# Less descriptor space in on-chip memory, and three more slots in the ring of weight tiles

**Profiler page.** One profiled execution on the slowest core, in us unless ns is written; L12 is line 12 of the kernel. 1 busy time (PEld: TensorE's weight loads), 2 busy tenths in 40 slices (PEclk: granted clock), 3 DMA queues, 4 the chain that ended last, 5 costly groups with the idle time before them and its releaser, 6 DMA issues.

```text
span 698.7 us, 8209 instructions; the slowest of 8 cores (691.9 to 698.7 us)
## 1 busy us (share of the span) xinstructions
PE 633.5 (91%) x2804; PEld 429.5 (61%) x2804; DVE 562.3 (80%) x721; ACT 485.7 (70%) x660; POOL 91.2 (13%) x78
## 2 busy tenths in 40 slices
PE   4989999999999989997999999999998886878786
PEld 3978877777657566655666666666655553434343
DVE  3985558974396886897999999999997887778776
ACT  5855343344555878785989888889877776666664
POOL 3581000051166530002000000000000000000000
PEclk9998999999999998999999999999999999999999
DMA  8999444655658899999999999999999999999994
GB/s 220 298 317 323 146 133 126 186 164 178 189 193 257 251 314 341 302 326 342 313 343 331 326 334 325 336 338 317 338 329 329 339 307 343 334 319 342 317 340 163
DMA packets 60643, 198.57 MB, mean 284 GB/s; under 512 B 6918, under 2 KB 13846, under 8 KB 60536
## 3 DMA queue, kind: packets, MB, share of 16 engines
q1 hardware_dynamic: 60042, 196.47, 86.2%
q0 software_dynamic: 560, 1.58, 1.4%
HBM read 197.46 MB, written 0.57 MB: 283 GB/s over the span
## 4 chain that ended last, share of the span: by engine, by line
PE 36%; DVE 25%; DMA 23%; ACT 5%; issue 5%; POOL 3%; SPq 2%; ACTq 0%; POOLq 0%
DVE w_lo L946 20%; DMA w_raw<-in_w_down 16%; PE bank L1160 9%; PE bank L1162 9%; PE bank L1161 9%; DMA w_raw<-in_w_up 5%; ACT w_hi L723 4%; POOL x_sum L649 2%; DVE conv L1125 2%; DMA x_raw<-in_xT 2%; PE bank L1166 2%; SPq L568 1%; PE bank L1350 1%; PE bank L1332 1%; PE bank L1167 1%
## 5 line engine op out<-in xcount | busy, mean ns | idle before, releaser
L946 DVE TENSOR_TENSOR w_lo<-w_raw,w_hi 128x1024 fp32r<-128x1024 f32 (+1 forms) x367 | 438.8, 1224 | 87.4 <-ACT w_hi L723 86.2
L723 ACT ACTIVATE w_hi<-w_raw 128x1024 fp32r<-128x1024 f32 (+1 forms) x369 | 374.4, 1044 | 109.8 <-PE bank L1162 54.2
L1160 PE MATMUL bank<-w_hi,acts_hi 128*128 128x512 f32 (+2 forms) x304 | 120.4, 396 | 3.8 <-DVE w_lo L946 3.8
L1162 PE MATMUL bank<-w_hi,acts_lo 128*128 128x512 f32 (+2 forms) x304 | 117.0, 385 | 0.0
L1161 PE MATMUL bank<-w_lo,acts_hi 128*128 128x512 f32 (+2 forms) x304 | 116.9, 385 | 0.0
L1166 PE MATMUL bank<-w_hi,gated 128*128 128x512 f32 x176 | 78.6, 447 | 27.8 <-DVE w_lo L946 26.6
L1160 PE MATMUL bank<-w_hi,x_stack 128*66 128x512 f32 x176 | 71.4, 406 | 4.4 <-DVE w_lo L946 3.9
L1166 PE MATMUL bank<-w_hi,x_stack 128*128 128x512 f32 x176 | 73.7, 419 | 0.9 <-DVE w_lo L946 0.8
L1166 PEld LDWEIGHTS bank<-w_hi,gated 128*128 128x128 f32 x176 | 33.2, 189 | 64.3 <-DVE w_lo L946 46.6
L1167 PE MATMUL bank<-w_lo,x_stack 128*128 128x512 f32 x176 | 70.0, 398 | 0.0
L1162 PE MATMUL bank<-w_hi,x_lo 128*66 128x512 f32 x176 | 69.8, 397 | 0.0
(11 more groups left out here) (183 smaller groups left out, 618.0 us busy)
## 6 DMA issues: line engine op xcount, KB each, us to landing
w_raw<-in_w_up SPq DMA_DIRECT2D x176, 512.0 KB, 18.4
w_raw<-in_w_down SPq DMA_DIRECT2D x87, 512.0 KB, 19.1
w_raw<-in_w_in SPq DMA_DIRECT2D x64, 512.0 KB, 7.5
w_raw<-in_w_out SPq DMA_DIRECT2D x32, 512.0 KB, 9.5
x_raw<-in_xT SPq DMA_DIRECT2D x7, 512.0 KB, 12.0
w_raw<-in_w_ckv SPq DMA_DIRECT2D x8, 328.0 KB, 12.4
resid<-in_xq POOLq DMA_DIRECT2D x1, 528.0 KB, 10.3
x_raw<-in_xT SPq DMA_DIRECT2D x2, 256.0 KB, 5.1
```

The lines of the kernel that those rows point to most:

```text
L723: ins = nc.scalar.activation(dst, src, ACT.Copy, scale=scale)
L946: v.tensor_tensor(w_lo[slot][:, :, 0:m], w_raw[slot][:, :, 0:m], wide(w_hi[:, i % HI_RING, :, 0:m]), ALU.subtract).then_inc(lo_ready, 1)
L1160: nc.tensor.matmul(o, l_hi, r_hi, start=start, stop=False)
L1162: return nc.tensor.matmul(o, l_lo, r_hi, start=False, stop=stop)
```

**Timings so far.**

- time, three runs: 699.16, 712.14 and 722.92 us (median 712.14 us)
- span of the profiled execution, slowest core: 698.7 us
- spans of the eight cores: 691.9 to 698.7 us
- busy: TensorE, VectorE, ScalarE, GpSimd: 91%, 80%, 70%, 13%
- HBM read, written: 197.46 MB, 0.57 MB
- transfers issued by SyncE (q1): share of the 16 DMA engines: 86.2%
- transfers issued by GpSimd (q0): packets, MB, share: 560, 1.58 MB, 1.4%
- w_in, w_up, w_down tile: median from issue to landing: 7.5, 18.4, 19.1 us

**Computes.**

```python
h = rms_norm(x, norm1_g); proj = h @ w_in        # 2048 x 4936, split into three head groups
oa = diff_attention(...)                         # 4 heads, dense, chunk-causal
ob = sliding_window_attention(...)               # 8 heads, window 128, learned sinks
oc = dsa_attention(...)                          # 4 heads, top-128 keys of an indexer
x = x + concatenate([oa, ob, oc]) @ w_out        # 2048 x 2048
h = rms_norm(x, norm2_g)
g, u = split(h @ w_up)                           # 2048 x 11264
g = causal_dwconv(g, conv_w, conv_b)             # width 3
x = x + (gelu(g) * u) @ w_down                   # 5632 x 2048
```

**Patch.** The kernel's memory plan ends 12 KB later in each partition, and the line `ring = (nc.sbuf_usable_end - at) // TILE`, which is unchanged, gives 19 slots in place of 16. All instructions, their sizes and their order on each engine stay; the slots that the tiles are assigned to, and with them the waits ahead of the loads, follow from the ring.

```diff
-    nc = bacc.Bacc("TRN2", target_bir_lowering=False, num_devices=CORES)
+    nc = bacc.Bacc("TRN2", target_bir_lowering=False, num_devices=CORES, dynamic_dma_scratch_size=4096)
```

**Forecast.** The weight stream was taken as the bound from 250 us, with TensorE the limit between 125 and 175 us. 712.1 - 4.8 = 707.3 us, less if cores disturb each other little; predicted 706 us, range 692 to 717 us.

**After the run.** New time over old: 0.9924, so faster.

The changed kernel took 694.95 us as the median of four runs (694.13 to 717.42 us); the kernel before, with one more run beside it, 705.88 us (699.16 to 722.92 us). Both medians contain executions in which some cores were disturbed; the ratio leaves those out and is 0.9924, 95% interval 0.9907 to 0.9941, which of the 699.4 us that are left before (699.16 and 699.63 us) is a gain of 5.3 us (4.1 to 6.5 us). As a plain difference of means, 699.4 less 694.7 us (694.13, 694.87 and 695.03 us), it is 4.7 us.

The account below looks back on a forecast made before the run.

Parts of the forecast that it names:

- The size of the gain: Whole stream: three more slots move 3 x 524,288 bytes = 1.57 MB before 250 us; at 330 GB/s, 4.8 us gained.
- The absolute time: Whole kernel: 712.1 - 4.8 = 707.3 us, less if cores disturb each other little, as in the 698.7 us execution; predicted 706 us.
- The smaller descriptor space should touch only the transfers that GpSimd issues.: GpSimd-issued transfers: only these should be touched, 1.4% of the DMA time, all small and early.
- The slower rival, fewer weight transfers in flight, 759 us: From 250 us on: 145 MB move at 298 GB/s, 487 in place of 440 us; slower by over 2%, chance 0.06.
- When the head start is made: Before 250 us, in idle DMA time while TensorE is the limit; 125 to 175 us has DMA 0.55 busy, 177 GB/s.
- From there to the end the DMA engines stay saturated, so the head start should be kept.: From 250 us to the end: DMA engines stay busy, so the 1.57 MB moved earlier, worth 4.8 us, should be kept.

**Why the prediction was right, and where a step of it was loose.**

The main cause is the one forecast: three more slots let the weight stream run further ahead while TensorE holds the loads back, and since the DMA engines are then busy nearly all the time to the end (0.95 to 1.00 from 250 to 680 us on the slowest core), the last tile lands earlier by about that much. By 215 us the changed kernel had moved 2.0 MB more than before, as the mean of the eight cores, and at 520 us it was still 2.0 MB ahead. The engines feel it only late: with every ring that was run, VectorE had made the low parts of 131 tiles by 350 us (130.9 to 131.6, mean of the cores), but by 600 us of 314.8 with the change, 310.6 before and 309.3 with three slots fewer than before. The cause is shown by undoing either part. With the smaller descriptor space and 16 slots the kernel took 697.67 us beside 698.35 us before, ratio 0.9999 (0.9987 to 1.0011). With the larger descriptor space and 13 slots it lost 0.80% (0.51 to 1.09%). With the three slots present only up to about 450 us it gained 0.72% (0.56 to 0.88%), and with the slots added only from about 425 us 0.05% (-0.08 to 0.18%).

**The size of the gain.** Three tiles of 524,288 bytes at 330 GB/s gave 4.8 us; measured were 5.3 us (4.1 to 6.5 us). The term holds within the interval, but the 1.57 MB behind it were a little small: the head start was 2.0 MB, about four tiles, because slots also join and leave the ring at set tiles. At 330 GB/s that would be 6.2 us, inside the interval as well, so the times do not decide between the two.

**The absolute time.** The forecast of 706 us was 11 us too high, because it subtracted the gain from a median of 712 us, of three runs between 699 and 723 us; the profiled execution, with a span of 698.7 us, it named only as a reason for less. That was the better base: 698.7 - 4.8 = 693.9 us is within 1.1 us of the measured 694.95 us. The range of 692 to 717 us would also have held a kernel that gained nothing (699 us), so that the measured time lies in it is no evidence for the mechanism; the four runs told above are.

**The smaller descriptor space should touch only the transfers that GpSimd issues.** Right: 560 packets, 1.58 MB, in all kernels, and no cost in the run that changed only the space. (They were not all small and early, as the prediction had it: one of 528 KB was issued at 282 us; it landed after 9.9 us with the change and 10.3 us before.) The Trainium skill agrees in "SBUF — State Buffer", section "SBUF size: 192, 224, or 256?": the scratch of 16 KiB is the ring of descriptors for the DMAs that software on GpSimd prepares. In "DMA: Bandwidth & Descriptors", section "Terms", the Trainium skill has the descriptors that software makes written to rings in on-chip memory, and those that hardware makes fed to the engines directly. The runs agree, by the ratio 0.9999, and the page of the profile counts SyncE's loads as "hardware_dynamic" (196.47 MB) and GpSimd's transfers as "software_dynamic" (1.58 MB); the runs don't show where a still smaller space would begin to cost.

**The slower rival, fewer weight transfers in flight, 759 us.** It did not come: w_up tiles landed after 18.1 us as the median, in place of 18.4, and the rate from 400 to 500 us was 331 GB/s, in place of 333.

**When the head start is made.** The prediction pointed to the stretch around 125 to 175 us, where the DMA engines are busy 0.55 of the time. Of the 2.0 MB by 215 us, 0.94 MB were there by 75 us already: the DMA share from 35 to 75 us rose from 0.90 to 0.97 on the slowest cores. What counted in these traces was a stretch with loads waiting for slots and idle DMA time, and the first is before 75 us.

**"From there to the end the DMA engines stay saturated, so the head start should be kept."** This step was loose. A head start is kept only as long as the ring has room for it, and loads go on waiting for slots until nearly 400 us although the DMA engines look full: the idle time between loads was 39 us from 300 to 350 us. With the three slots withdrawn at about 245 us the kernel had the whole head start at 250 us (2.2 MB), but 0.65 MB at 400 us, and gained 0.42% (0.22 to 0.61%) in place of 0.76%; its DMA engines were busy 0.97 of the time from 300 to 400 us, in place of 1.00. The reverse, the slots added at 250 us, gained nothing (ratio 1.0014). So in this kernel the slots earn before 250 us and store after it. The runs put the end of the storing between 245 us, where taking the slots away cost nearly half of the gain, and 450 us, where it cost nothing; that it is near 400 us is read from the idle time between loads, which ends there, and was not tried.

**What to carry to other kernels.**

When a stage bound by an engine is followed by one bound by the weight stream, a further slot in the first is worth about one tile's transfer time at the end: here three slots gave 5.3 us where three tiles take 4.8 us, and three fewer cost 5.6 us. It was tried from 13 to 19 slots only. Find the memory for it in the first stage, and in the second only until the last load that waits for a slot. Read that moment from how loads are issued: a short issue after idle time means that slots are the limit, a long issue that the queue is full. A wait for a slot is worth removing only if the DMA engines run dry behind it. When runs of a kernel scatter by more than the expected gain, subtract the gain from the span of the execution whose trace was read, not from the median.

**What the runs showed of the hardware.**

From 400 us on the queue of weight loads does not get deeper with the ring. There 11 to 13 tiles of 512 KB were issued and not landed on the three cores counted in the trace (0, 3 and 6), with rings of 13, 16 and 19 slots alike (by the lists of kernel.py 30, 32 and 36 slots at tile 200, with those that join later), except as the loads ran out. At that depth the issuing instruction itself takes longer: 1.38 us as the median from 400 to 520 us before, against 0.33 us early. In those 120 us 76 loads were issued, one per 1.58 us, which is the time that 512 KB take at 332 GB/s; the long issue is read here as SyncE held until the transfers ahead have made room. A profile can book part of that time to the engine that frees slots; with three slots added at about 425 us the kernel took 698.28 us beside 698.35 us, so slots were not what SyncE lacked.
